# A hybrid attention layer on eight cores: steps grouped in twos, matmuls of the dense layers on both sides of the values product, input slabs laid out one after the other

## The chip, the cores and the metric

One Trainium2 chip, all 8 cores. Each core computes one of the 8 batch entries and nothing is exchanged between them. The metric is the device time of the slowest core in microseconds (us). A core has TensorE (PE; its weight loads are PEld in the profile), VectorE (DVE), ScalarE (ACT), GpSimd (POOL) and SyncE (SP). Matmul results land in PSUM, which has 8 banks of 128 x 512 float32. TensorE runs at 1.2 or 2.4 GHz, whichever is granted.

## The reference

```python
h = x @ w_in                                   # x: 2048 x 1024 a core, w_in: 1024 x 4608
qa, ka, va, za, qb, kb, vb, zb, ga, gb = jnp.split(h, IN_OFFSETS, axis=-1)
# mixer A: 8 heads of 64, 2 KV heads, |t-s| <= 128, ALiBi penalty, a sink logit per head
ya = windowed_sink_attention(qa, ka, va, sink_a)
ya = (ya * jax.nn.silu(za)) @ w_proj_a         # 512 -> 1024
# mixer B: 8 heads of 64, 2 KV heads, RMSNorm and rotary on q and k, dense softmax over 2048 keys
yb = blockwise_global_attention(axial_rope(rms_norm_heads(qb, qnorm_b)),
                                axial_rope(rms_norm_heads(kb, knorm_b)), vb)
yb = (yb * jax.nn.silu(zb)) @ w_proj_b
y = (sigmoid(ga + b_gate[:D]) * ya + sigmoid(gb + b_gate[D:]) * yb) @ w_out
return layer_norm(2 ** 0.25 * x + y, ln_g, ln_b)
```

## The kernel before

**Recording.** The kernel is written as a stream of operations. `Sched` puts every operation on its engine in the order in which it was recorded, and a wait stands before it for each operation of another engine that it depends on. So the order of the Python code is the order on each engine. All matmuls are recorded by the helper `mm` (line 257), activations by `act` (276), two-operand vector operations by `tt` (279), scalar-tensor-tensor by `stt` (282), DMAs by `dma` (286).

**Start.** `load_ws` brings the weights of qb, kb, va, vb, ka (`d_ws` into WS, whose memory the trace calls SZ) in 8 slices of 128 x 1024, `load_xt` the transposed x (`d_xT` into XT) in pieces; for the first 512 tokens x and weights come alternately, later ones wait for earlier ones to land. All are issued by GpSimd and turn float32 into bfloat16. Then 16 tiles of 128 tokens are projected, normed, rotated and transposed into QB and KB (`s_part`, `s_post`, `s_tr`), until some 85 us.

**The attention loop.** 16 items of mixer B (16 steps each: 512 queries of one head pair against 128 keys) and 16 of mixer A (3 steps each) are ordered in four windows, one for each 512 queries (`Q`). A `Step` has `scores` (matmuls of 64 rows in pairs, PS<-QB,KB or PS<-QA,KA, into a pair of the PSUM banks 0 to 3), `exp` (ScalarE, PT<-PS), for A steps `bias` (VectorE multiplies PT by a table, PT<-PT,BIASC), `pv` (values, PS<-PT,VX, 32 columns wide, four side by side, bank 4) and `ones` (row sums, PS<-PT,ONES, bank 5). `epilogue` multiplies the item's result by the silu gate (O<-PS,SZ); what it returns, `turn`, takes the sums from bank 5 (TR<-PS).

**The dense work.** Between the steps `pump(n)` issues n matmuls of the dense layers from the list `fill`; each is cut into four of 32 columns side by side while `tiled` is set (so 8 of them are a group of 32 matmuls in the trace). Kinds in the trace: PS<-XT,WROT (local queries QA, silu inputs Z, merge gates), PS<-SZ,WR (branch projections), PS<-WR,T (output projection). A group fills bank 6 or 7 in turn and is then evicted: merge gates by a tanh on ScalarE (G<-PS,CVH), Z by a tanh and a VectorE operation (SZ<-G,PS), projections by VectorE (G<-G,PS, of every two a sum T<-G), QA by a VectorE cast. In `add_p3` two gate groups (32 matmuls each) stand ahead of two projection groups (16 each). The share of a batch is what is left to do in the window divided by the batches left. `step_jobs` and `tick` issue small postponed VectorE work and weight DMAs, one at a time; `quiet` holds the jobs back.

**One iteration** of the loop takes one batch: two B steps, or one A step. It records the scores and exps of what comes two steps later, then `pv` of its own steps, then `ones` of up to four steps at once, then O, the bias of the next batches, TR, and all its dense matmuls. Buffers: 6 slots of PT, 2 of QA (`n % 2`), and the x tiles of the end are loaded into slots of T, QB and QA (`xslot`, `xrg`), token tile 15 after the loop, when the last reader of QA's slot 1 is done.

**The end.** After the loop, from about 551 us on, dense work for the last 512 tokens and the layer norm remain.

Of the kernel before, what the change touches and what calls it, by code (L numbers as in the profile page):

```python
# [8 lines left out]
F32 = mybir.dt.float32  # L9
# [161 lines left out]
def build_program():  # L171
    nc = bass.Bass("TRN2", target_bir_lowering=False)
    d_xT = nc.dram_tensor("xT", [4, 128, 4096], F32, kind="ExternalInput").ap()
    d_x = nc.dram_tensor("x", [SEQ, DM], F32, kind="ExternalInput").ap()
    d_ws = nc.dram_tensor("ws", [128, 8192], F32, kind="ExternalInput").ap()
    d_wg = nc.dram_tensor("wg", [7, 128, 4096], F32, kind="ExternalInput").ap()
    d_wpa = nc.dram_tensor("wpa", [128, 4096], F32, kind="ExternalInput").ap()
    d_wpb = nc.dram_tensor("wpb", [128, 4096], F32, kind="ExternalInput").ap()
    d_wo = nc.dram_tensor("wo", [128, 8192], F32, kind="ExternalInput").ap()
# [9 lines left out]
    with contextlib.ExitStack() as es:  # L189
# [11 lines left out]
        PT = sb("PT", [128, 6, 2, 512], BF16)  # L201
# [5 lines left out]
        QA = sb("QA", [128, 2, 4, 512], BF16)  # L207
# [27 lines left out]
        XB += [QBF[:, i, :] for i in range(3)] + [QAF[:, i, :] for i in range(2)]  # L235
# [59 lines left out]
        def load_ws(kc, after=()):  # L295
            dma("pool", WS[:, kc, :], d_ws[:, kc * 1024:(kc + 1) * 1024], [RG_SZ] + list(after), [("WS", kc)])

        def load_xt(n, k0, k1, after=()):
            dma("pool", XT[:, n, k0:k1, :], d_xT[n, :, k0 * 512:k1 * 512].rearrange("p (k t) -> p k t", t=512),
                list(after), [("XT", n, k) for k in range(k0, k1)])  # L300

        def wg_piece(g, slot, f):
            dma("pool", WROT[:, slot, f, :, :],
                d_wg[g, :, f * 1024:(f + 1) * 1024].rearrange("p (k c) -> p k c", c=128), [], [("W", slot, f)])
# [255 lines left out]
        def xrg(t):  # L560
            return {2: RG_B0, 3: RG_B1, 4: RG_B2, 5: RG_Q0, 6: RG_Q1}.get(xslot(t), RG_T)
# [124 lines left out]
        seq = [0, 1, 2] + [0, 3, 4, 5, 6, 1, 2] * 2 + [3, 4, 5, 6] * 2  # L686
# [52 lines left out]
        for c in range(4):  # L739
            add_qa(g_qa, c, 1)  # L740
# [14 lines left out]
        class Step:  # L755
            def __init__(self, it, kind, c, Q, idx, last):
# [4 lines left out]
                self.slot = k % 6  # L761
# [120 lines left out]
        weights = [1.0 for _ in all_b]  # L882
        left_b = [sum(x for x, (w, _) in zip(weights, all_b) if w == k) for k in range(4)]
# [25 lines left out]
        def window_fill(w):  # L909
# [4 lines left out]
            if w == 3:  # L914
                switch(RG_Q0)
                for t in range(9, 12):
                    background((lambda t: lambda: load_x(t))(t))
            if w < 3:
                add_qas(w + 1)
# [56 lines left out]
        started = 1  # L976
        carry = 0.0
        owed = []
        biased = set()
        for i, (w, bt) in enumerate(all_b):  # L980
            if i < len(closing):
                closing[i]()
            while started < len(all_b) and sum(len(b_) for _, b_ in all_b[i + 1:started]) < 2:
                start_batch(all_b[started][1])
                started += 1
            for st in bt:
                st.pv()
            owed.extend(bt)
            if len(owed) == 4 or bt[-1].last:
                for st in owed:  # L990
                    st.ones()
                owed.clear()
            if bt[-1].last:
                turn = epilogue(bt[-1].kind, bt[-1].c, bt[-1].Q)
            for k in (i + 1, i + 2):
                if k < len(all_b) and k not in biased and (k == i + 1 or not all_b[i + 1][1][-1].last):
                    biased.add(k)
                    for st in all_b[k][1]:
                        st.bias()
            if bt[-1].last:  # L1000
                turn()
# [4 lines left out]
            left_b[w] -= weights[i]
            pump(n_mm // 2)
            step_jobs()
            pump(n_mm - n_mm // 2)
            quiet[0] = any(k < len(all_b) and all_b[k][1][0].kind == "A" for k in (i + 1, i + 2))  # L1010
# [7 lines left out]
        switch(RG_Q1)  # L1018
        load_x(15)
# [26 lines left out]

def _const_tables():
# [58 lines left out]
```

How the kernel before makes its waits and increments, by code:

```python
        def run_stream(e, engobj):  # L116
            waited = {}
            def wait(semkey, sem, val):
                if waited.get(semkey, 0) >= val:
                    return
                waited[semkey] = val
                engobj.wait_ge(sem, val)
            for o in streams[e]:
                for d in o.deps:
                    p = ops[d]
                    if p.dma:
                        wait(("d",) + p.dsem, dsems[p.dsem[0]][p.dsem[1]], p.dval)
                    elif self._need_sync(p, o):
                        wait(("e", p.eng), esem[p.eng], p.cnt)
                if o.dma:
                    sem = dsems[o.dsem[0]][o.dsem[1]]
                    if o.dval > 16:
                        wait(("d",) + o.dsem, sem, o.dval - 16)
                    o.fn(engobj).then_inc(sem, 16)
                else:
                    ins = o.fn(engobj)
                    if o.signal:
                        ins.then_inc(esem[e], 1)
            if e in DMA_POOL:
                last = {}
                for o in streams[e]:
                    if o.dma:
                        last[o.dsem] = o.dval
                for k, v in last.items():
                    wait(("d",) + k, dsems[k[0]][k[1]], v)
```

## Time and profile before

| | |
|---|---|
| median of 3 runs | 631.74 us (631.27 to 701.59) |
| profiled execution | 632.53 us; span of its slowest core 630.8 us |
| spans of the 8 cores | 624.4 to 630.8 us, granted clock 0.986 to 0.990 |
| PE busy | 577.2 us, 91% of the span |
| PEld, DVE, ACT, POOL busy | 263.4, 375.7, 389.9, 124.2 us |
| chain that ended last | PE 80%, issue 5%, DVE 5%, ACT 4%, DMA 4% |

The profile is of core 4. Its span is first to last instruction; 1.7 us of the execution lie around it. Busy time of PE is the union of modelled matmul times; a matmul of 512 columns is shown with some 0.38 us although the next starts long before that, so a group's spacing (start to start) says more than its busy time, and a wait shows as an idle time that is about 0.18 us shorter than the spacing it adds.

### The profile page before, as it was taken

The page shows a single profiled execution, that of the slowest core. Times are in us where ns is not written, and L with a number is a line of the kernel's source. Part 1 is how long each engine was busy: PE and PEld are TensorE (multiplying, and loading weights), DVE is VectorE, ACT ScalarE, POOL GpSimd, SP SyncE. Part 2 cuts the span into 40 slices and gives each one's busy share as a digit, 9 for nine tenths or more (in the row PEclk, how much of TensorE's full clock was granted, in tenths as well). Part 3 has the DMA queues.
Part 4 walks back from the last instruction along what each step waited for, and adds up shares of the span by engine and source line. Part 5 has one row for each costly group of instructions (what it writes and reads, how often), then busy time and mean ns, then how long its engine had stood idle before and what let it go on. Part 6 is the DMA issues. An engine that isn't in the chain of part 4 may idle for free.

```text
span 630.8 us, 21781 instructions; the slowest of 8 cores (624.4 to 630.8 us)
## 1 busy us (share of the span) xinstructions
PE 577.2 (91%) x8451; PEld 263.4 (42%) x8464; DVE 375.7 (60%) x766; ACT 389.9 (62%) x515; POOL 124.2 (20%) x193
## 2 busy tenths in 40 slices
PE   2789988999999899999999999999999999999990
PEld 1256643334443434444444444444444444444440
DVE  3088871334665454447865776467577555697367
ACT  0055668888986767766857576767767787612210
POOL 3267643022011101111121111111111101021022
PEclk9889999999999999999999999999999999999996
DMA  8976906677246444343478247636962443169003
GB/s 132 167 113 104 148 16 129 107 103 119 66 61 110 59 65 66 43 66 52 58 113 171 35 86 131 107 52 123 171 163 36 104 67 53 19 171 161 3 15 120
DMA packets 26806, 58.14 MB, mean 92 GB/s; under 512 B 3024, under 2 KB 5200, under 8 KB 26448
## 3 DMA queue, kind: packets, MB, share of 16 engines
q0 software_dynamic: 21520, 39.36, 44.7%
q1 hardware_dynamic: 5184, 17.38, 8.1%
q8 instruction: 69, 1.13, 0.8%
q14 instruction: 33, 0.27, 0.2%
HBM read 86.65 MB, written 8.39 MB: 151 GB/s over the span
## 4 chain that ended last, share of the span: by engine, by line
PE 80%; issue 5%; DVE 5%; ACT 4%; DMA 4%; POOL 1%; DVEq 0%; ACTq 0%; POOLq 0%
PE PS L257 79%; ACT PT L276 3%; DMA SZ<-ws 3%; DVE QB L282 1%; DMA XT<-xT 1%; PE PS L421 1%; ACT G L276 1%; DVE STT L586 1%; DVE G L282 1%; DVE WR L279 0%; DVE QA L282 0%; POOL T L279 0%; POOL SM L279 0%; DVE TR L830 0%; ACT WR L276 0%
## 5 line engine op out<-in xcount | busy, mean ns | idle before, releaser
L276 ACT ACTIVATE PT<-PS 128x1024 bf16<-128x1024 f32 (+1 forms) x304 | 293.6, 1018 | 85.5 <-PE PS L257 84.7
L257 PE MATMUL PS<-XT,WROT 128*32 128x512 bf16 (+1 forms) x3174 | 220.2, 379 | 5.8 <-DVE G L282 3.7
L257 PEld LDWEIGHTS PS<-XT,WROT 128*32 128x32 bf16 (+1 forms) x3176 | 96.0, 97 | 88.7 <-issue 10.0
L286 POOL DMA_DIRECT2D WROT<-wg x100 | 53.5, 536 | 325.2 <-PE PS L257 317.2
L257 PE MATMUL PS<-PT,VX 128*32 128x512 bf16 (+3 forms) x1376 | 97.7, 358 | 1.2 <-ACT WR L276 0.7
L257 PE MATMUL PS<-QB,KB 64*128 64x512 bf16 x512 | 81.0, 381 | 7.1 <-ACT PT L276 6.4
L276 ACT ACTIVATE G<-PS,CVH 128x512 f32<-128x512 f32 x64 | 44.1, 689 | 60.4 <-PE PS L257 60.4
L282 DVE SCALAR_TENSOR_TENSOR G<-G,PS 128x512 f32<-128x512 f32 x64 | 43.0, 681 | 64.1 <-PE PS L257 62.3
L257 PE MATMUL PS<-SZ,XT 128*128 128x384 bf16 (+1 forms) x249 | 57.3, 374 | 16.0 <-DMA XT<-xT 15.7
L257 PE MATMUL PS<-SZ,WR 128*32 128x512 bf16 (+1 forms) x830 | 64.4, 379 | 2.6 <-ACT G L276 2.0
L257 PE MATMUL PS<-WR,T 128*32 128x512 bf16 (+1 forms) x734 | 60.7, 379 | 0.8 <-DVE SZ L282 0.5
L257 PE MATMUL PS<-PT,ONES 128*32 128x256 bf16 (+1 forms) x1216 | 47.3, 272 | 1.5 <-issue 1.5
L282 DVE SCALAR_TENSOR_TENSOR SZ<-G,PS 128x512 bf16<-128x512 f32 x32 | 21.9, 685 | 44.6 <-ACT G L276 22.8
L257 PEld LDWEIGHTS PS<-PT,VX 128*32 128x32 bf16 x1376 | 22.2, 94 | 59.1 <-issue 56.7
L257 PEld LDWEIGHTS PS<-QB,KB 64*128 64x128 bf16 x512 | 18.2, 93 | 66.4 <-issue 64.5
L279 DVE TENSOR_TENSOR O<-PS,SZ 128x512 f32<-128x512 f32 x32 | 22.0, 688 | 35.1 <-PE PS L257 34.9
L257 PEld LDWEIGHTS PS<-SZ,XT 128*128 128x128 bf16 x256 | 24.9, 102 | 38.9 <-issue 23.0
L257 PEld LDWEIGHTS PS<-PT,ONES 128*32 128x32 bf16 x1216 | 32.2, 97 | 16.9 <-issue 1.7
L257 PEld LDWEIGHTS PS<-SZ,WR 128*32 128x32 bf16 (+1 forms) x832 | 26.8, 97 | 28.0 <-issue 5.0
L279 POOL TENSOR_TENSOR WR<-WR 128x320 f32<-128x320 f32 x32 | 33.0, 1054 | 25.9 <-DVE WR L279 25.9
L257 PEld LDWEIGHTS PS<-WR,T 128*32 128x32 bf16 (+1 forms) x736 | 26.6, 97 | 27.0 <-issue 1.5
L279 POOL TENSOR_TENSOR SM<-SM,NHALF 128x1 f32<-128x1 f32 x16 | 12.3, 767 | 122.4 <-DVE SM L595 115.1
(68 smaller groups left out, 455.5 us busy)
## 6 DMA issues: line engine op xcount, KB each, us to landing
WROT<-wg POOLq DMA_DIRECT2D x100, 256.0 KB, 5.1
T<-x SPq DMA_DIRECT2D x8, 512.0 KB, 6.5
out<-T SPq DMA_DIRECT2D x8, 512.0 KB, 3.6
QB<-x SPq DMA_DIRECT2D x6, 512.0 KB, 5.7
out<-QB SPq DMA_DIRECT2D x6, 512.0 KB, 4.5
SZ<-ws POOLq DMA_DIRECT2D x8, 256.0 KB, 8.1
XT<-xT POOLq DMA_DIRECT2D x2, 1024.0 KB, 10.5
WR<-wo POOLq DMA_DIRECT2D x8, 256.0 KB, 7.0
```

The source lines that it names most:

```text
L257: s.op("pe", lambda e: e.matmul(out, lhsT=lhsT, rhs=rhs, start=start, stop=stop, skip_group_check=skip), reads=reads, writes=writes)
L276: s.op("act", lambda e: e.activation(out=out, in_=in_, func=func, **kw), reads=reads, writes=writes)
L279: s.op(eng, lambda e: e.tensor_tensor(out=out, in0=in0, in1=in1, op=op), reads=reads, writes=writes)
L282: s.op("dve", lambda e: e.scalar_tensor_tensor(out=out, in0=in0, scalar=scalar, in1=in1, op0=op0, op1=op1), reads=reads, writes=writes)
L286: s.op(eng, lambda e: e.dma_start(out=out, in_=in_), reads=reads, writes=writes, dma=True)
L421: s.op("pe", (lambda o_, i_: lambda e: e.transpose(o_, i_, IDENT[:]))(o_, i_), reads=[("QO", i), ("IDENT",), RG_W], writes=pk(bk))
L586: s.op("dve", lambda e: e.bn_stats(out=STT[:, st, 6 * h:6 * h + 6], in_=xh), reads=[("XB", i, h), rg], writes=[("STT", st, h)])
```

## The change

1. `batches` takes two steps at a time over the whole window, so an A item's third step shares a batch with the first of the next item. A window of 76 steps has 38 batches (before: 44).
2. One iteration: scores and exps of the next batch; half of the dense share; for each of its two steps `pv` and at once `ones`; O and TR if an item ends; the other half of the dense share; last the bias of the next batch. Where the first step of the batch ends an item, its `pv` and `ones` stand right behind the scores, then all the dense share, then the second step.
3. PT has 4 slots (6 before), QA 3 (2 before). The queries QA of 512 tokens are computed one window earlier: those of `Q` = 2 in window 0, of `Q` = 3 in window 1, none in window 2. One group of weights (4 DMAs of 256 KB) less is loaded. The x tile 15 is loaded at the start of window 3.
4. In HBM each slab of 128 x 1024 float32 that a weight DMA reads, and each pair of 512-token chunks of x, lies in one contiguous piece; before, its rows of 4 KB were 16 or 32 KB apart. The two large loads of x, contiguous before too, read 4 KB runs now.

```diff
+    d_xT = nc.dram_tensor("xT", [4, 4, 128, 1024], F32, kind="ExternalInput").ap()
+    d_ws = nc.dram_tensor("ws", [8, 128, 1024], F32, kind="ExternalInput").ap()
+    d_wg = nc.dram_tensor("wg", [7, 4, 128, 1024], F32, kind="ExternalInput").ap()
...
-        PT = sb("PT", [128, 6, 2, 512], BF16)
+        PT = sb("PT", [128, 4, 2, 512], BF16)
...
-        QA = sb("QA", [128, 2, 4, 512], BF16)
+        QA = sb("QA", [128, 3, 4, 512], BF16)
...
-            dma("pool", WS[:, kc, :], d_ws[:, kc * 1024:(kc + 1) * 1024], [RG_SZ] + list(after), [("WS", kc)])
+            dma("pool", WS[:, kc, :], d_ws[kc], [RG_SZ] + list(after), [("WS", kc)])
...
-        seq = [0, 1, 2] + [0, 3, 4, 5, 6, 1, 2] * 2 + [3, 4, 5, 6] * 2
+        seq = [0, 1, 2] + [0, 3, 4, 5, 6, 1, 2] + [3, 4, 5, 6, 1, 2] + [3, 4, 5, 6] * 2
...
         for c in range(4):
-            add_qa(g_qa, c, 1)
+            add_qa(g_qa, c, 1, False)
+        for c in range(4):
+            add_qa(g_qa, c, 2)
...
         def batches(steps):
             out, i = [], 0
             while i < len(steps):
-                n = 1 if steps[i].kind == "A" else 2
-                out.append(steps[i:i + n])
-                i += n
+                out.append(steps[i:i + 2])
+                i += 2
...
-            if w < 3:
-                add_qas(w + 1)
+            if w == 1:
+                add_qas(3)
...
+        def finish(st):
+            st.pv()
+            st.ones()
+            return epilogue(st.kind, st.c, st.Q) if st.last else None
+
+        def dense_part(n):
+            pump(n // 2)
+            step_jobs()
+            pump(n - n // 2)
...
+            after = all_b[i + 1][1] if i + 1 < len(all_b) else []
+            start_batch(after)
+            quiet[0] = any(st.kind == "A" for st in after)
...
+            if bt[0].last:
+                turn = finish(bt[0])
+                turn()
+                dense_part(n_mm)
+                for st in bt[1:]:
+                    finish(st)
+            else:
+                pump(n_mm // 2)
+                turn = [finish(st) for st in bt][-1]
+                if turn:
+                    turn()
+                step_jobs()
+                pump(n_mm - n_mm // 2)
+            for st in after:
+                st.bias()
+            quiet[0] = False
```

**How the instructions stand.** Every form of matmul occurs as often as before. TensorE goes over to score matmuls 163 times before and 152 times now. The rows that follow are the built programs' own, first TensorE in window 0 among B items, before (two iterations):

```order
L257 MATMUL PS<-QB,KB 128x512 x4
L257 MATMUL PS<-PT,VX 32x512 x8
L257 MATMUL PS<-PT,ONES 32x256 x16
L257 MATMUL PS<-XT,WROT 32x512 x16
L257 MATMUL PS<-QB,KB 128x512 x4
L257 MATMUL PS<-PT,VX 32x512 x8
L257 MATMUL PS<-XT,WROT 32x512 x12
L257 MATMUL PS<-QB,KB 128x512 x4
```

The same place now (one iteration and the next scores; a line number is one less there):

```order
L256 MATMUL PS<-QB,KB 128x512 x4
L256 MATMUL PS<-XT,WROT 32x512 x8
L256 MATMUL PS<-PT,VX 32x512 x4
L256 MATMUL PS<-PT,ONES 32x256 x4
L256 MATMUL PS<-PT,VX 32x512 x4
L256 MATMUL PS<-PT,ONES 32x256 x4
L256 MATMUL PS<-XT,WROT 32x512 x12
L256 MATMUL PS<-QB,KB 128x512 x4
```

The sums stand in every iteration instead of every other, and the dense share is 20 or 24 matmuls instead of 12 or 16, cut in two.

Second, TensorE at the first A item of window 1 now: after two A steps, the third A step shares a batch with a B step, and its values (32x384 and 32x128) follow the scores at once.

```order
L256 MATMUL PS<-QB,KB 128x512 x2
L256 MATMUL PS<-XT,WROT 32x512 x16
L256 MATMUL PS<-PT,VX 32x128 x4
L256 MATMUL PS<-PT,VX 32x384 x4
L256 MATMUL PS<-PT,ONES 32x256 x4
L256 MATMUL PS<-PT,VX 32x256 x8
L256 MATMUL PS<-PT,ONES 32x256 x4
L256 MATMUL PS<-XT,WROT 32x512 x4
L256 MATMUL PS<-SZ,WR 32x512 x16
L256 MATMUL PS<-QB,KB 128x512 x4
L256 MATMUL PS<-PT,VX 32x384 x4
L256 MATMUL PS<-PT,VX 32x128 x4
```

Third, VectorE at the same item, before:

```order
L279 TENSOR_TENSOR O<-PS,SZ 128x512
L279 TENSOR_TENSOR PT<-PT,BIASC 128x1024 x2
L830 STREAM_TRANSPOSE TR<-PS 128x256
L282 SCALAR_TENSOR_TENSOR G<-G,PS 128x512 x2
L279 TENSOR_TENSOR T<-G 128x512
L279 TENSOR_TENSOR PT<-PT,BIASC 128x1024
```

and now:

```order
L278 TENSOR_TENSOR O<-PS,SZ 128x512
L832 STREAM_TRANSPOSE TR<-PS 128x256
L278 TENSOR_TENSOR PT<-PT,BIASC 128x1024 x2
L839 RECIPROCAL D<-TR 128x16
L281 SCALAR_TENSOR_TENSOR G<-G,PS 128x512
L278 TENSOR_TENSOR PT<-PT,BIASC 128x1024
```

The bias of the first two A steps stands behind TR and no longer ahead of the iteration's evictions; that of the third stands directly behind the eviction of a projection group (G<-G,PS).

## Rows read from the trace of the kernel before

**Rows 1.** The page's first line: span and cores.

```profile
span 630.8 us, 21781 instructions; the slowest of 8 cores (624.4 to 630.8 us)
```

**Rows 2.** By stretch: busy us (instructions) of PE, PEld, DVE, ACT, POOL; PEclk, DMA share, GB/s.

```profile
98.00:190.00 92.00, 85.16 (x1412) 36.70 (x1408) 39.33 (x84) 78.25 (x92) 15.44 (x30) 1.00 0.60 102
190.00:300.00 110.00, 104.31 (x1836) 45.86 (x1832) 58.65 (x127) 74.95 (x87) 13.81 (x26) 1.00 0.46 65
300.00:456.00 156.00, 156.00 (x2762) 69.73 (x2754) 104.26 (x217) 109.97 (x128) 21.80 (x39) 1.00 0.60 104
456.00:551.00 95.00, 91.50 (x1590) 41.22 (x1582) 58.92 (x127) 69.94 (x79) 10.07 (x17) 1.00 0.40 76
```

**Rows 3.** Waits of PE from 98 to 190 us: total, times, longest.

```profile
PE PS L257 <- ACT PT L276: 6.2, 15, 1.1
```

**Rows 4.** Waits of PE from 190 to 300 us.

```profile
PE PS L257 <- DVE G L282: 2.8, 2, 1.7
PE PS L257 <- ACT G L276: 1.5, 2, 1.0
```

**Rows 5.** Timeline, window 0: start, duration, instruction, [idle before <-releaser].

```profile
128.17 3.88 ACT L276 ACTIVATE PT<-PS 128x1024 bf16<-128x1024 f32 x4 [0.75 <-PE PS L257]
...
129.58 0.39 PE L257 MATMUL PS<-QB,KB 64*128 64x512 bf16 x2
...
130.25 0.39 PE L257 MATMUL PS<-QB,KB 64*128 64x512 bf16 x2 [0.28 <-ACT PT L276]
```

**Rows 6.** Timeline of PE alone in window 2, where it never waits.

```profile
363.48 0.60 PE L257 MATMUL PS<-QB,KB 64*128 64x512 bf16 x4
364.02 0.62 PE L257 MATMUL PS<-PT,VX 128*32 128x512 bf16 x8
364.46 0.61 PE L257 MATMUL PS<-PT,ONES 128*32 128x256 bf16 x16
364.90 1.90 PE L257 MATMUL PS<-XT,WROT 128*32 128x512 bf16 x32
366.73 0.60 PE L257 MATMUL PS<-QB,KB 64*128 64x512 bf16 x4
```

**Rows 7.** Timeline, window 1: a gate group that ends behind the scores.

```profile
227.96 0.61 PE L257 MATMUL PS<-QB,KB 64*128 64x512 bf16 x4
...
228.50 1.94 ACT L276 ACTIVATE PT<-PS 128x1024 bf16<-128x1024 f32 x2 [0.73 <-PE PS L257]
...
229.16 1.04 PE L257 MATMUL PS<-SZ,WR 128*32 128x512 bf16 x16
...
230.32 0.69 ACT L276 ACTIVATE G<-PS,CVH 128x512 f32<-128x512 f32 x1
...
231.16 0.62 PE L257 MATMUL PS<-SZ,WR 128*32 128x512 bf16 x8 [0.97 <-ACT G L276]
```

**Rows 8.** Timeline, window 1: VectorE at the end of an item ahead of A.

```profile
211.73 0.69 DVE L279 TENSOR_TENSOR O<-PS,SZ 128x512 f32<-128x512 f32 x1 [4.54 <-PE PS L257]
...
212.34 1.34 DVE L279 TENSOR_TENSOR PT<-PT,BIASC 128x1024 bf16<-128x1024 bf16 x2
213.59 0.44 DVE L830 STREAM_TRANSPOSE TR<-PS 128x256 f32<-128x256 f32 x1
213.96 1.25 DVE L282 SCALAR_TENSOR_TENSOR G<-G,PS 128x512 f32<-128x512 f32 x2
...
214.75 0.61 PE L257 MATMUL PS<-XT,WROT 128*32 128x512 bf16 x8 [1.68 <-DVE G L282]
```

**Rows 9.** The chain that ended last, end of the start: start, us, what.

```profile
18.77 7.85 DMA XT<-xT
```

**Rows 10.** By stretch as in Rows 2: strided loads (first), contiguous loads of x (second).

```profile
18.00:27.00 9.00, 5.00 (x25) 2.09 (x24) 0.00 (x0) 0.00 (x0) 2.64 (x5) 0.96 1.07 155
...
34.00:45.00 11.00, 8.97 (x57) 5.28 (x58) 9.72 (x20) 5.97 (x19) 7.09 (x8) 0.84 0.74 117
```

**Rows 11.** Groups of instructions of PEld: line, names, count | busy us, mean ns | idle before.

```profile
L257 PEld LDWEIGHTS PS<-PT,VX 128*32 128x32 bf16 x1376 | 22.2, 94 | 59.1 <-issue 56.7
```

More of the change, by code:

```diff
@@ L303, in wg_piece @@
             dma("pool", WROT[:, slot, f, :, :],
-                d_wg[g, :, f * 1024:(f + 1) * 1024].rearrange("p (k c) -> p k c", c=128), [], [("W", slot, f)])
+                d_wg[g, f].rearrange("p (k c) -> p k c", c=128), [], [("W", slot, f)])
         bg = []
@@ L760, in __init__ @@
                 self.pair = 2 * (k % 2)
-                self.slot = k % 6
+                self.slot = k % 4
                 if kind == "B":
@@ L880, in build_program @@
         all_b = [(w, bt) for w, its in enumerate(windows) for bt in batches(make(its))]
-        weights = [1.0 for _ in all_b]
-        left_b = [sum(x for x, (w, _) in zip(weights, all_b) if w == k) for k in range(4)]
+        left_b = [sum(w == k for w, _ in all_b) for k in range(4)]
         def start_batch(bt):
@@ L982, in build_program @@
                 closing[i]()
[L983 to L1001, printed above, removed]
+            after = all_b[i + 1][1] if i + 1 < len(all_b) else []
+            start_batch(after)
+            quiet[0] = any(st.kind == "A" for st in after)
             rem = sum(len(f[1]) for f in fill) + (len(cur[0][1]) - cur[0][4] if cur[0] is not None else 0)
-            share = rem * weights[i] / left_b[w] + carry
+            share = rem / left_b[w] + carry
             n_mm = int(share)
             carry = share - n_mm
[L1006 to L1010, printed above, removed]
+            left_b[w] -= 1
+            if bt[0].last:
[14 more added lines that the diff above has]
+            quiet[0] = False
             tick()
@@ L1045, in _pack, with _slabs @@
     return np.ascontiguousarray(m.reshape(128, k * len(cols)))
+def _slabs(m):
+    return np.ascontiguousarray(m.reshape(128, -1, 1024).transpose(1, 0, 2))
 def _const_tables():
@@ L1075 @@
         groups.append(_cols(GA_ + 256 * g, 256) + _cols(GB_ + 256 * g, 256))
-    wg = np.stack([np.concatenate([_pack(w, g[128 * f:128 * f + 128]) for f in range(4)], axis=1) for g in groups], axis=0)
+    wg = np.stack([np.stack([_pack(w, g[128 * f:128 * f + 128]) for f in range(4)], axis=0) for g in groups], axis=0)
     rows = np.array(_pair_idx(0), dtype=np.int64)
     every = _cols(0, DM)
-    wpa = _pack(np.asarray(w_proj_a, np.float32)[0][rows], every)
-    wpb = _pack(np.asarray(w_proj_b, np.float32)[0][rows], every)
-    wo = _pack(np.asarray(w_out, np.float32)[0], every)
+    wpa = _slabs(_pack(np.asarray(w_proj_a, np.float32)[0][rows], every))
+    wpb = _slabs(_pack(np.asarray(w_proj_b, np.float32)[0][rows], every))
+    wo = _slabs(_pack(np.asarray(w_out, np.float32)[0], every))
     cvec = np.zeros((128, 20), np.float32)
```

43 lines of the change are left out of this document (18 added, 25 removed).

## The prediction

> **What bounds the kernel now.** I read first the page: TensorE is busy 91% of a span of 630.8 us [rows 1] and carries 80% of the chain. Then the busy time by stretch, to see where the other 9% lie [rows 2]. From 300 to 456 us TensorE has no idle time at all; from 98 to 190 us it is idle 92 - 85.16 = 6.8 us, from 190 to 300 us 5.7 us, from 456 to 551 us 3.5 us. Then the waits of TensorE: in the first stretch they are for the exps [rows 3], in the second for evictions by VectorE and by ScalarE's tanh [rows 4]. So there are two things to price: what a pass of the loop costs when nothing waits, and which waits go or come.
>
> Without waits [rows 6], start to start: four scores 0.54, eight values 0.44, sixteen sums 0.44, 32 dense matmuls 1.83 us. Values and sums both stream 1,024 columns in 0.44, so the scores (also 1,024) hold 0.1 too much, and the 32 dense ones (4,096 columns, 1.73 to 1.76) another 0.1 on their way to the scores. A visit to the scores costs about 0.2 us beside its streaming, and a dense matmul 0.054 us.
>
> **A wait costs more than its idle time.** In window 0 two scores start at 129.58 and the next two at 130.25 [rows 5]: 0.67 us, where 0.21 is streaming. 0.46 is lost and 0.28 is shown. I add 0.18 for each wait.
>
> **Window 0 (98 to 190 us).** Lost: 6.8 + 15 x 0.18 = 9.5 us. The mechanism: exps start 0.54 us after the scores begin (227.96 to 228.50 [rows 7]), two take 1.94, and the second pair of scores of the next iteration may start 0.14 us after the second exp has ended (128.17 + 1.94 = 130.11, then 130.25 [rows 5]). That second pair comes 0.27 us behind the first, so an iteration must last 0.54 + 1.94 + 0.14 - 0.27 = 2.35 us. Before, iterations without sums last 0.54 + 0.44 + 16 x 0.054 + 0.1 = 1.94 us and wait 0.4, those with sums last 2.38 and do not wait. Now each iteration has its own sums (0.22) and 20 or 24 dense matmuls: 0.54 + 0.44 + 0.22 + 1.08 + 0.1 = 2.38 us, or 2.60. That is just enough. A tanh behind the exps (0.69 in rows 7) does not fit wholly into the ScalarE gap of 2.38 - 1.94 = 0.44; I keep 2.2 us for that and for the window's ends. **-7.3 us**, between -9.5 (nothing waits) and -3 (each of some 16 tanhs costs its 0.25 more, and the beginning is as before).
>
> **Windows 1 to 3, what goes.** Lost now: 5.7 + 0 + 3.5 idle and some ten waits of 0.18, 11.0 us. From 190 to 300 us, 5.7 - 2.8 - 1.5 = 1.4 us are not for evictions; I keep 1.4 there and as much behind 456. The rest, 8.2 us, goes in its present form: rows 8 show VectorE doing O and both bias operations (212.34 to 213.68) ahead of the evictions, which TensorE waits 1.68 us for. Now the bias stands last. **-8.2 us**.
>
> **What comes in its place: tanhs behind exps.** Rows 7 show the mechanism. A pair of gate groups ends at 229.16, 0.2 us into the dense share; its tanh queues behind the exps and starts at 230.32; the second projection group, 16 matmuls later, needs that bank and starts at 231.16, which is 3.20 us after the scores began. From 300 to 456 us nothing waits, because the share is 32 there and groups end with iterations. The new share is 32 to 36 in windows 1 and 2, and 24 to 28 in window 3, in halves. Of the 24 gate pairs, I find in TensorE's order 8 that end inside the first half, behind the scores. If the group ends k matmuls into a half of 16, the second projection group stands at 0.54 + 0.86 + 0.66 + 0.054k = 2.06 + 0.054k, so it waits 1.14 - 0.054k. With k = 12, 8 in window 1, 16, 8, 4 in window 2, the same sum for halves of 12 in window 3 (0.70 and 0.92), and 1.2 where only one step stands between: 0.5 + 0.7 + 1.2 + 0.3 + 0.7 + 0.9 + 0.7 + 0.9. **+6.0 us**, between 3 (half of them already loosened by other waits) and 10.
>
> **And bias behind evictions.** A bias operation takes 0.67 [rows 8]. Values of an A item's first step are due at 0.54 + 0.86 = 1.40 us in the iteration, of its second at 1.73. O and TR of the item before start at about 2.06 and take 0.69 + 0.44 = 1.1 [rows 8], the two bias operations end at 4.5, that is 1.45 into the next iteration of 3.1: in time. An eviction that stands between them (0.65) costs 0.4; an eviction and the sum T<-G (1.3) cost 1.1. In VectorE's order I find four of the first and three of the second kind. One third step, the item shown in the second and third order above, has its values 0.54 us behind the scores, while the eviction of a group that ended with the last iteration and then its bias take 0.15 + 0.65 + 0.67: 1.0 us. With 0.5 in window 0 that is 1.6 + 3.3 + 1.0 + 0.5 = 6.4; waits overlap, I take four fifths. **+5.1 us**, between 1 and 12.
>
> **Fewer visits to the scores.** 163 - 152 = 11, each 0.2: **-2.2 us** (-2.4 to -1).
>
> **Values and sums in turns.** Values stand in 304 blocks instead of 176, sums in 304 instead of 80. Eight values take 0.44 where 1,024 columns at 2.4 GHz are 0.427, and the sums behind them 0.44 [rows 6]: a change of block holds 0.013 at most. 128 x 0.013: **+1.7 us**. A return from sums to values is nowhere in this trace. From below it costs nothing; from above as much as the way from dense work to scores, 0.1, that is 139 x 0.1 = 14 us. It is nearest to the way from values to sums, which shares all 128 rows with it, and I take that. A weight load of the values takes 94 ns [rows 11]. By the Trainium skill (TensorE: Matmul & The Clock Gate, The mechanism) a weight load overlaps with running matmuls only when the row group differs, which speaks against this change; by it each return would stand for a load, 139 x 0.094 = 13 us more. In rows 6, 16 sums with 16 weight loads on the same rows take 0.44 us, 27 ns each, so the trace does not agree.
>
> **The start.** The chain is DMA up to 18.77 + 7.85 = 26.6 us [rows 9]. Strided loads move 155 / 1.07 = 145 GB/s per unit of DMA share, the contiguous x 117 / 0.74 = 158 [rows 10], 9% more at most; the first is the start's slowest stretch, so I take a little over half of it, 5% of 25 us: **-1.2 us**, between 0 and -4 (the spread of the cores' spans, 624.4 to 630.8 [rows 1], is mostly laid down in the start). The Trainium skill (DMA: Bandwidth & Descriptors, Latency and other measured facts) shows a loss from row pitches of 512 KiB and more and says nothing of 16 or 32 KB; by it the start gains nothing and the sum is 1.2 us longer.
>
> **At nothing.** The queries computed a window earlier move 128 matmuls from window 2 to window 0; TensorE streams them in either. The load of x tile 15 stands ahead of the end's dense work in either case. Four weight DMAs less: nobody waits for them. Two PT slots less: a slot is written in the iteration after its sums, which stand ahead of it on TensorE anyway. The end has the same instructions.
>
> **Sum.** -7.3 - 8.2 + 6.0 + 5.1 - 2.2 + 1.7 - 1.2 = -6.1 us, on the execution's 632.5: 626.4. Median 631.7 lies 0.8 below the profiled time, so **625.6 us**.
>
> **Rivals.** (a) *The new waits hardly show*: ScalarE and VectorE find slack, since every wait of TensorE gives them time, and the start gains more. Then the gain is -7.3 - 8.2 + 3 + 1 - 2.2 + 1.7 - 3 = -15, 616.7 us. For it speaks that exps fill only 62% of ScalarE; against it that a tanh ready in the first half has two exps ahead whatever the load. 0.22. (b) *Lost alignment*: all tanh and bias waits at their upper bounds, 10 + 12 instead of 11.1, +10.9: 636 us, a wash. 0.16. (c) *Bias last on VectorE makes TensorE slower than before.* There are 29 batches with A steps. If VectorE's backlog at an iteration's end is one postponed operation more than I read, each waits a bias and an eviction, 1.3 us: 38 instead of 5.1, 658 us. It decides from 0.4 us a batch on (12 us is even, 0.85 is 2% slower). Against it: quiet holds jobs back there. 0.06. (d) *Block changes between sums and values cost a drain*: +14 - 0, 640 us; 0.05. (e) *The layout does nothing and window 0 still waits* (-3 instead of -7.3, start 0): 631 us, the change does not do what it is for; with my other terms. 0.08. My forecast, 620 to 631: 0.43.
>
> **Numbers.** Two per cent (619 and 644) is about what a measurement tells from no change. Below 619 lie (a)'s greater part and a little of mine: 0.2. Above 644 (c) and a tail of (b) and (d): 0.07. Range 614 to 636: from the middle of (a)'s lower side to (b).
>
> **What would show it.** Window 0: waits for exps under 2 us. Between 300 and 456 us: TensorE is no longer free of idle time, with waits for ScalarE's G and VectorE's PT, together 8 to 14 us over the loop. Start: the XT load lands before 26 us. Values blocks of four at 0.21 to 0.23 us each and sums at 0.11. Wrong I am if values behind sums start later than that, if waits for PT by bias exceed 10 us, or if the start changes by over 4 us.

## The result and the profile after

The changed kernel takes 632.76 us (median of 20 runs), the one before 631.25 (20 runs, taken beside them); the ratio is 1.0025, interval 1.0017 to 1.0032. It is slower by 1.5 us. The forecast of 625.6 had the wrong sign; the time lies in the range of 614 to 636 and within 2% of before, for which the prediction left a chance of 0.73, but above the 620 to 631 that it held likeliest (0.43).

The profiled execution took 632.42 us. Its page, first line [as rows 1]:

```profile
span 630.9 us, 21841 instructions; the slowest of 8 cores (628.3 to 630.9 us)
```

The cores lie closer together than in rows 1 (624.4 to 630.8), the slowest is where it was. Busy time by stretch, columns as in rows 2:

```profile
98.00:190.00 92.00, 86.61 (x1476) 38.37 (x1472) 42.12 (x92) 75.35 (x86) 13.10 (x25) 1.00 0.58 101
190.00:300.00 110.00, 104.68 (x1860) 46.60 (x1851) 59.75 (x132) 76.19 (x87) 13.65 (x26) 1.00 0.41 65
300.00:456.00 156.00, 151.58 (x2648) 66.44 (x2644) 100.88 (x213) 110.44 (x128) 19.31 (x34) 1.00 0.49 99
456.00:551.00 95.00, 90.70 (x1578) 39.92 (x1580) 56.45 (x120) 69.51 (x78) 11.23 (x19) 1.00 0.39 79
```

From 98 to 190 us TensorE is idle 5.4 us (6.8 before). From 300 to 456 us, where it had no idle time, it is idle 4.4 us. What it waits for over the span (total us, times, longest):

```profile
PE PS L256 <- DMA XT<-xT: 15.5, 5, 11.2
PE PS L256 <- DVE PT L278: 10.0, 12, 1.2
PE PS L256 <- ACT G L275: 4.5, 7, 1.1
PE PS L256 <- ACT PT L275: 2.1, 4, 0.6
...
PE PS L256 <- DVE G L281: 1.6, 3, 0.8
```

and the same view of before:

```profile
PE PS L257 <- ACT PT L276: 7.2, 17, 1.1
PE PS L257 <- DVE G L282: 4.3, 4, 1.7
...
PE PS L257 <- ACT G L276: 2.0, 3, 1.0
...
PE PS L257 <- DVE PT L279: 0.5, 2, 0.3
```

The waits for exps (ACT PT) and for evictions (DVE G) went, 7.8 us. Waits for the bias (DVE PT) came, 9.5 us, and for tanhs (ACT G), 2.5 us.

**By phase.** In the mean over the cores the first score matmul starts at 81.1 us (before 83.4). In the median the loop, from there to the first dense matmul of the end (PS<-XT,WROT), takes 468.8 (464.1), the end 79.4 (79.6). So the start gained 2.3 us and the loop lost 4.7. The next table has the median over the cores, from the first score matmul of mixer B in a window to that of the next (window 3: to the last sums). Windows 2 and 3 begin with an A item in all rows, so the scores of that item are counted with the window before; the sum over windows 1 to 3 is free of this.

| us | window 0 | 1 | 2 | 3 |
|---|---|---|---|---|
| before | 101.3 | 130.8 | 125.8 | 104.2 |
| after | 104.4 | 129.4 | 124.1 | 109.8 |
| after without bias | 101.1 | 123.8 | 121.7 | 105.5 |
| before without bias | 100.7 | 129.1 | 125.6 | 102.6 |
| bias in the middle | 102.9 | 125.5 | 122.9 | 107.5 |
| and gates in fours | 102.8 | 124.6 | 122.9 | 105.8 |

The 128 matmuls of queries that moved from window 2 to window 0 are worth 128 x 0.054 = 6.9 us in either.

### The profile page after: what moved, and what is told of

It is laid out like the page before. It is cut to its first block, busy times and chain, and to the rows that moved or that the text cites. A ratio compares the mean times of both kernels' runs of the same rounds, so it can differ in the third digit from the quotient of the medians.

```text
span 630.9 us, 21841 instructions; the slowest of 8 cores (628.3 to 630.9 us)
## 1 busy us (share of the span) xinstructions
PE 574.4 (91%) x8451; PEld 262.0 (42%) x8464; DVE 374.0 (59%) x766; ACT 390.5 (62%) x515; POOL 123.5 (20%) x189
## 4 chain that ended last, share of the span: by engine, by line
PE 79%; DVE 7%; issue 5%; DMA 5%; ACT 3%; POOL 1%; DVEq 0%; ACTq 0%; POOLq 0%
PE PS L256 78%; DMA SZ<-ws 3%; DMA XT<-xT 2%; ACT G L275 2%; ACT PT L275 2%; DVE PT L278 1%; DVE QB L281 1%; PE PS L421 1%; DVE G L281 1%; DVE STT L586 1%; DVE T L281 0%; DVE O L278 0%; DVE QA L281 0%; POOL T L278 0%; DVE TR L832 0%
## 5 line engine op out<-in xcount | busy, mean ns | idle before, releaser
L275 ACT ACTIVATE PT<-PS 128x1024 bf16<-128x1024 f32 (+1 forms) x304 | 292.9, 1016 | 99.9 <-PE PS L256 94.2
L256 PE MATMUL PS<-XT,WROT 128*32 128x512 bf16 (+1 forms) x3174 | 235.7, 380 | 1.8 <-DVE QB L281 0.6
L256 PEld LDWEIGHTS PS<-XT,WROT 128*32 128x32 bf16 (+1 forms) x3176 | 86.8, 96 | 100.5 <-issue 38.9
L256 PE MATMUL PS<-PT,VX 128*32 128x512 bf16 (+3 forms) x1376 | 110.5, 354 | 11.7 <-DVE PT L278 10.0
L285 POOL DMA_DIRECT2D WROT<-wg x96 | 51.4, 536 | 316.5 <-PE PS L256 312.0
L256 PE MATMUL PS<-PT,ONES 128*32 128x256 bf16 (+1 forms) x1216 | 86.7, 272 | 0.3 <-issue 0.3
L256 PE MATMUL PS<-SZ,WR 128*32 128x512 bf16 (+1 forms) x830 | 69.2, 381 | 6.0 <-ACT G L275 4.5
L256 PE MATMUL PS<-SZ,XT 128*128 128x384 bf16 (+1 forms) x249 | 55.2, 364 | 15.8 <-DMA XT<-xT 15.5
L256 PE MATMUL PS<-WR,T 128*32 128x512 bf16 (+1 forms) x734 | 64.1, 380 | 0.3 <-DVE T L278 0.2
L256 PEld LDWEIGHTS PS<-PT,VX 128*32 128x32 bf16 x1376 | 35.0, 96 | 54.4 <-issue 25.6
L278 DVE TENSOR_TENSOR WR<-PS,T 128x512 f32<-128x512 f32 (+1 forms) x64 | 26.8, 481 | 12.8 <-PE PS L256 12.7
```

The lines of the kernel that those rows point to most:

```text
L256: s.op("pe", lambda e: e.matmul(out, lhsT=lhsT, rhs=rhs, start=start, stop=stop, skip_group_check=skip), reads=reads, writes=writes)
L275: s.op("act", lambda e: e.activation(out=out, in_=in_, func=func, **kw), reads=reads, writes=writes)
L278: s.op(eng, lambda e: e.tensor_tensor(out=out, in0=in0, in1=in1, op=op), reads=reads, writes=writes)
L285: s.op(eng, lambda e: e.dma_start(out=out, in_=in_), reads=reads, writes=writes, dma=True)
```

## The experiments

Times are medians; ratios stand against the kernel before, in runs on the same chip.

**1. The slabs alone, in the kernel before.**

```diff
-    d_ws = nc.dram_tensor("ws", [128, 8192], F32, kind="ExternalInput").ap()
+    d_ws = nc.dram_tensor("ws", [8, 128, 1024], F32, kind="ExternalInput").ap()
...
-            dma("pool", WS[:, kc, :], d_ws[:, kc * 1024:(kc + 1) * 1024], [RG_SZ] + list(after), [("WS", kc)])
+            dma("pool", WS[:, kc, :], d_ws[kc], [RG_SZ] + list(after), [("WS", kc)])
```

(and so for xT, wg, wpa, wpb, wo)

> The kernel before with part 4 of the change alone (contiguous slabs). In the two profiles the first scores start at 80.8 to 85.4 us before (mean of the cores 83.4) and at 80.3 to 82.4 (mean 81.1) in the changed kernel. Theory 1, the slabs do that: 2 us off, 629 us, loop of 463.6 to 466.6 us as before. Rival, the start varies from run to run and the slabs do nothing: 631.3 us.

Measured: 627.57 us, ratio 0.9933 [0.9921, 0.9945], a gain of 4.2 us over 631.91.

**2. The changed kernel with the old layout**, the same edit backwards.

> The changed kernel with the old layout in HBM. If the slabs give 2 us, this takes 634.5 to 635 us, and the new loop alone costs 3.5 us against before. If they give nothing, 632.8 us, and the loop costs 1.5.

Measured: 636.38 us, 1.0079 [1.0064, 1.0094]. The slabs are worth 4.2 us in the old loop and 636.4 - 632.8 = 3.6 in the new one. The new loop alone makes the kernel 4.5 to 5 us slower: the slabs hid most of a loss. Both gains are larger than the 2 us expected.

Where the slabs gain can be read at the start, where x and the first weights arrive. TensorE of before (core 4), timeline:

```profile
26.76 2.40 PE L257 MATMUL PS<-SZ,XT 128*128 128x384 bf16 x6 [2.83 <-DMA XT<-xT]
...
30.89 3.19 PE L257 MATMUL PS<-SZ,XT 128*128 128x384 bf16 x16
```

and of the slabs alone (core 2):

```profile
25.94 1.29 PE L257 MATMUL PS<-SZ,XT 128*128 128x384 bf16 x6 [2.25 <-DMA XT<-xT]
...
28.72 3.19 PE L257 MATMUL PS<-SZ,XT 128*128 128x384 bf16 x16
```

On these two cores the last piece of x lands 0.8 us earlier, and the work up to the sixteen matmuls then takes 2.78 us instead of 4.13, most of it since the six matmuls behind the wait run at 1.29 us and not at 2.40: at the upper level of TensorE's clock (2.4 GHz) and not at the lower (1.2). Over the eight cores of each run (medians), the DMA engines move 155 GB/s from 18 to 27 us before and 165.5 with the slabs alone, and that piece lands at 26.6 and 25.4 us; in the changed kernel it is 150.5 GB/s and 26.8 us with the old layout, 164 and 25.2 with the slabs. From 18 to 34 us the granted clock is 0.89 on six of the eight cores of before and 1.00 on two; with the slabs it is 1.00 on seven (0.96 on one), in the changed kernel 1.00 on seven, and in the changed kernel with the old layout 0.79 to 0.89 on five. The loop is 463.5 to 463.8 us on all cores with the slabs alone, against 463.6 to 466.6 before: the other part of the 4.2 us. What holds some cores of before there is not shown; on the slowest core the waits of TensorE name 2.5 us of "issue" before, and none of note with the slabs alone.

**3. The bias between the halves of the dense share**, behind O and TR, in the changed kernel.

```diff
         def dense_part(n, after):
             pump(n // 2)
+            for st in after:
+                st.bias()
             step_jobs()
...
                 if turn:
                     turn()
+                for st in after:
+                    st.bias()
                 step_jobs()
                 pump(n_mm - n_mm // 2)
-            for st in after:
-                st.bias()
```

> The changed kernel with the bias operations of the next batch recorded between the two halves of the dense share (behind O and TR) instead of behind all of it. Theory A, the loss sits in values that wait for a bias behind evictions (PE waits for DVE PT 10.0 us in 12 waits, some 12 with what they hide): these fall to 3 us or less, evictions behind the bias cost 2 to 3 as they did before, 625 to 627 us. Theory B, it sits in tanhs behind exps (PE waits for ACT G 4.5 us) or in the blocks of four: no change, 632 to 633 us.

Measured: 624.43 us, 0.988 [0.9864, 0.9896]; 8.3 us less than the changed kernel. Its waits of TensorE:

```profile
PE PS L256 <- ACT G L275: 4.5, 7, 1.1
...
PE PS L256 <- DVE PT L278: 1.9, 3, 1.2
PE PS L256 <- DVE G L281: 1.9, 4, 0.7
```

The bias wait falls from 10.0 us (12 times) to 1.9 (3 times), all else stays within 0.4 us. One of the three that are left is the longest of the changed kernel (1.15 us, at 155 us), which is taken up again below. With 0.18 for each of the nine waits that is 8.1 + 1.6 = 9.7 us, of which 8.3 are found in the time.

**4 and 5. No bias**, in the changed kernel and in the kernel before (it leaves the bias out of the A steps).

```diff
-                if self.kind == "A":
+                if self.kind == "A" and False:
```

> The changed kernel without the bias operations (the A steps' probabilities are not multiplied by the ALiBi and window table). Theory A: all waits for DVE PT go, and evictions find VectorE free: 618 to 621 us. Theory B: 630 to 632 us, since no tanh comes earlier.

> The kernel before without the bias operations (the A steps' probabilities are not multiplied by the table). The changed kernel lost 14 us less without them. Theory A (the place of the bias at the end of an iteration is what costs): here the bias costs only the evictions behind it, 3 to 5 us: 626 to 628 us. Rival (the bias costs VectorE time wherever it stands): 12 us or more, 618 to 620 us.

Measured: 618.75 us, 0.9792 [0.9777, 0.9808], and 628.09, 0.9955 [0.9933, 0.9978]. The bias costs 14.0 us in the changed kernel and 2.9 in the kernel before (by the windows of the table 15.6 and 4.1). In the changed one, without it, TensorE still waits for the tanhs, 4.5 us in 7 waits as in run 3. So both mechanisms are there, and they are apart. Between run 3 and run 4 lie 5.7 us, of which the named waits show 2.4; the rest is open.

**6. A steps one at a time again**, else the changed kernel.

```diff
-                out.append(steps[i:i + 2])
-                i += 2
+                n = 1 if steps[i].kind == "A" else 2
+                out.append(steps[i:i + n])
+                i += n
```

> The changed kernel with one A step a batch, as before (176 visits to the scores instead of 152, 44 batches a window). If a visit costs 0.2 us as read, 24 visits cost 5 us; the bias has one operation instead of two at an iteration's end, which gives back some 4 of the 12 us: 633 to 635 us. If twos are what makes the bias late, it falls to 626 to 628 us.

Measured: 658.57 us, 1.0435 [1.0416, 1.0453]: a miss, 25.8 us more than the changed kernel where 2 or a gain was expected.

```profile
PE PS L256 <- DVE PT L278: 25.2, 20, 2.1
```

An iteration of one A step is shorter, and VectorE's chain from the end of the last iteration does not fit in it. Timeline of this kernel at 190 us:

```profile
189.37 0.34 PE L256 MATMUL PS<-QA,KA 64*128 64x384 bf16 x2
...
189.55 0.60 ACT L275 ACTIVATE G<-PS 128x512 f32<-128x512 f32 x1 [0.24 <-PE PS L256]
...
190.25 0.69 DVE L281 SCALAR_TENSOR_TENSOR SZ<-G,PS 128x512 bf16<-128x512 f32 x1 [1.99 <-ACT G L275]
...
190.85 0.69 DVE L278 TENSOR_TENSOR PT<-PT,BIASC 128x1024 bf16<-128x1024 bf16 x1
...
191.69 0.40 PE L256 MATMUL PS<-PT,VX 128*32 128x384 bf16 x8 [1.98 <-DVE PT L278]
```

Steps in twos are thus the part of the change that carries a bias placed last. (Visits to the scores: 176 instead of 152, 24 x 0.2 = 4.8 us of the 25.8.)

**7. All of the dense share behind the values**, else the changed kernel.

```diff
-                pump(n_mm // 2)
                 turn = [finish(st) for st in bt][-1]
                 if turn:
                     turn()
-                step_jobs()
-                pump(n_mm - n_mm // 2)
+                dense_part(n_mm)
```

> The changed kernel with all the dense share behind the values, none between scores and values. The bias of an A step is due 0.86 us earlier: theory A says some 12 batches wait 0.6 to 0.9 more, +8, and windows of B steps do not change: 638 to 642 us. If the half between scores and values only moves tanhs behind exps, it gains 2 to 3: 630 us.

Measured: 647.25 us, 1.025 [1.023, 1.0271]: 14.5 more than the changed kernel where at most 9 were expected.

```profile
PE PS L256 <- DVE PT L278: 19.2, 16, 2.1
```

**12. The same with the bias in the middle** (edit of run 3, then that of run 7).

> The kernel with the bias between the halves (624.4 us) and no dense work between scores and values: all of it behind the values, with the bias in its middle. With the bias last this cost 14 us (647.3 against 632.8). If the dense work ahead of the values is there to give the bias time, and the bias now comes half a share earlier, it costs 2 to 4 us: 626 to 629 us. If it has a worth of its own (exps of window 0), 630 or more.

Measured: 634.96 us, 1.0051 [1.0032, 1.0071]: 10.5 over run 3, as 14.5 over the changed kernel in run 7. TensorE waits 7.5 us for DVE PT (9 times; run 3: 1.9, 3) and 4.3 for DVE G (5; 1.9, 4). The half share between scores and values is worth 10 to 14 us in the new loop. Of the 10.5 us the longer waits for bias and evictions are 5.6 + 2.4 and 7 x 0.18, 9.3 us: without that half share the values come before VectorE has done its work.

**8. The kernel before with its bias moved last** in the iteration.

```diff
-            for k in (i + 1, i + 2):
-                if k < len(all_b) and k not in biased and (k == i + 1 or not all_b[i + 1][1][-1].last):
-                    biased.add(k)
-                    for st in all_b[k][1]:
-                        st.bias()
...
             pump(n_mm - n_mm // 2)
+            for k in (i + 1, i + 2):
+                ...
+                        st.bias()
```

> The kernel before with one thing of the change: the bias of the next batches recorded behind all the dense share of an iteration. Before, the bias costs 3 us in all (628.1 without it). Theory A, its place is the loss: values of A steps stand right behind the scores here, so some 24 of 35 iterations with A wait 0.5 to 1: 12 to 20 us more, 643 to 650 us. Rival, the late bias only hurts together with twos: 631 to 633 us.

Measured: 654.76 us, 1.0351 [1.0333, 1.0368], 22.4 more than before.

```profile
PE PS L257 <- DVE PT L279: 19.9, 15, 2.7
```

Against the 0.5 us (2 times) of before that is 19.4 us in 13 more waits; with 0.18 each 21.7, while the waits for evictions (DVE G) fall by 3.9; some 5 us of the 22.4 show in no wait. The clock is a part of them. All eight cores have these 15 waits with 19.8 to 19.9 us in all, but their loops, from the first scores to the last sums, last from 481.9 us (core 5, where the granted clock falls to its lower level once) to 489.6 (core 4, seven times). Behind the same wait of 1.92 us, 28 dense matmuls on core 4 and on core 5:

```profile
289.54 2.82 PE L257 MATMUL PS<-XT,WROT 128*32 128x512 bf16 x28
...
292.06 1.69 PE L257 MATMUL PS<-XT,WROT 128*32 128x512 bf16 x28
```

From 290 to 293 us the granted clock is 0.50 on core 4 and 1.00 on core 5. So the place of the bias alone does it, in the old loop too, by its waits and by what they do to the clock. (Expected were 643 to 650 us.) Runs 6 and 7 have such stretches in the loop too, none to two and one to three times a core, run 3 and the changed kernel none.

**9. Gate groups in fours** ahead of their projection groups, on top of run 3: the tanh of a gate group has more matmuls before its bank is wanted.

```diff
+                elif n < 3:
+                    fill.extend(g0 + g1 + p0 + p1)
```

> The changed kernel with the bias between the halves (624.4 us) and, in the windows, four gate groups ahead of four projection groups instead of two ahead of two. A tanh then has to be ready 16 matmuls later 12 times and not 24 times. If tanhs behind exps cost 6 us in this loop, half goes: 621 to 622 us. If not, 624 to 625; four projection groups in a row may cost VectorE waits of 0.3 each, +3.

Measured: 621.17 us, 0.9842 [0.9824, 0.9859], the fastest kernel here with all of the work: 1.6% faster than before.

```profile
PE PS L256 <- DVE G L281: 3.7, 6, 1.5
...
PE PS L256 <- ACT G L275: 0.6, 2, 0.3
```

The tanh waits fall by 3.9 us in 5 waits (4.8 with 0.18 each); 1.8 us in two more waits for evictions come (2.2). The rest, 2.6, agrees with the windows' sums, 458.8 and 456.1; the medians differ by 3.3.

**10. Two QA buffers again**, on top of run 3, with the queries computed one window ahead as before.

```diff
-        QA = sb("QA", [128, 3, 4, 512], BF16)
+        QA = sb("QA", [128, 2, 4, 512], BF16)
...
-            if w == 1:
-                add_qas(3)
+            if w < 3:
+                add_qas(w + 1)
```

> The kernel with the bias between the halves (624.4 us) and two QA buffers, so that the queries are computed as before, 128 dense matmuls a window later. Window 0 then has 17 dense matmuls an iteration instead of 21: 2.2 us where exps want 2.35. If that is the limit, some 20 iterations of B wait 0.15, +3 us: 627 to 628 us. If the dense work is only moved, 624 to 625 us.

Measured: 633.99 us, 1.0033 [1.0019, 1.0047]: 9.6 over run 3, more than either theory said. Window 0 takes 102.2 us where 102.9 - 6.9 = 96.0 would be due, so 6.2 of the 9.6 are there. Timeline of window 0, its dense share now 16 or 20:

```profile
120.65 0.60 PE L256 MATMUL PS<-XT,WROT 128*32 128x512 bf16 x8
...
121.19 0.85 PE L256 MATMUL PS<-QB,KB 64*128 64x512 bf16 x4
...
121.73 1.94 ACT L275 ACTIVATE PT<-PS 128x1024 bf16<-128x1024 f32 x2 [0.23 <-PE PS L256]
```

The four scores last 0.85 us and not 0.61: their second pair waits 0.24 for the exps, inside the group, where the view of waits counts little of it. On the profiled core, from 95 us on, 12 of the 29 groups of four in this window are stretched so, in run 3 one of 29; the difference is 2.8 us. Exps are short of time again once the share is 16; waits for bias (0.9 more), a tanh (0.6) and "issue" (0.7) make up part of the rest. The third buffer thus helps to pay the sums of window 0. Windows 1 to 3 hold another 2.7 us. A part is the clock: on five of the eight cores, the slowest among them, it falls to its lower level behind a wait of 2.2 us for an eviction at some 351 us, and the 20 dense matmuls that follow take 2.39 us (core 2) where they take 1.27 on core 1, whose clock stays up. The remainder is open (one weight group more is loaded).

**11. Items in the order B, A** in windows 1 to 3, on top of run 9.

```diff
-            windows.append([(kd, c, Q) for c in range(4) for kd in "AB"])
+            windows.append([(kd, c, Q) for c in range(4) for kd in "BA"])
```

> The kernel of gates in fours (621.2 us) with the items of windows 1 to 3 in the order B, A, B, A, so that two A items stand side by side only in window 0 (before: also in window 1). Each such pair costs 2 to 4 us of bias and O waits in window 0, so 619 us if it costs as much in window 1; 621 to 622 if other alignments decide.

Measured: 624.68 us, 0.9875 [0.9858, 0.9891], 3.5 over run 9: a miss. From each window's own first scores, which are those of an A item in run 9 and of a B item here, windows 1 and 2 gain 0.6 us each and window 3 loses 3.4. TensorE's waits there show one of 1.9 us for O; on six of the eight cores the granted clock also falls to its lower level at some 540 us. The rest is open.

## Why the prediction was right or wrong

**Window 0, right.** Forecast -7.3. Without bias the changed kernel takes 101.1 - 6.9 = 94.2 us, 7.1 less than before (6.5 less than before without bias). TensorE's waits for exps over the span are 2.1 us in 4 where 7.2 in 17 stood; two of the four, 1.1 us, lie behind 98 us (mark: under 2). Run 10 shows the condition from its other side: at a share of 16 the scores wait for exps again.

**Tanhs behind exps, right.** Forecast +6.0 for 8 gate pairs (its terms add up to 5.9); there are 7 waits, 4.5 + 7 x 0.18 = 5.8 us. One, timeline of the changed kernel [as rows 7]:

```profile
363.27 0.61 PE L256 MATMUL PS<-QB,KB 64*128 64x512 bf16 x4
...
365.63 0.69 ACT L275 ACTIVATE G<-PS,CVH 128x512 f32<-128x512 f32 x1
...
366.47 0.61 PE L256 MATMUL PS<-SZ,WR 128*32 128x512 bf16 x8 [0.53 <-ACT G L275]
```

The bank is free 366.47 - 363.27 = 3.20 us after the scores began, the figure of rows 7.

**Waits that go, visits: the sum agrees, the terms are not shown.** In windows 1 to 3 the forecast without the new bias was -8.2 + 6.0 and some three quarters of -2.2 and +1.7: -2.6. Without bias these windows take 351.0 us; before, less the 6.9 of queries, 353.9: -2.9. But the kernel before without its bias takes 357.3 - 6.9 = 350.4 there. So against an old loop that has no bias either, the new loop gains nothing in these windows (+0.6), and the -2.9 is the price that the old bias had.

**Values and sums in turns, cheaper than forecast.** Timeline of TensorE, changed kernel:

```profile
149.23 0.39 PE L256 MATMUL PS<-PT,VX 128*32 128x512 bf16 x4
...
149.45 0.28 PE L256 MATMUL PS<-PT,ONES 128*32 128x256 bf16 x4
...
149.56 0.39 PE L256 MATMUL PS<-PT,VX 128*32 128x512 bf16 x4
...
149.78 0.28 PE L256 MATMUL PS<-PT,ONES 128*32 128x256 bf16 x4
```

Values stand 0.22 us, sums 0.11 from start to start; the four matmuls of a block run side by side, and 512 and 256 columns at 2.4 GHz are 0.213 and 0.107. Over all such blocks the excess is 0.002 to 0.003 us, so the 128 more blocks of values cost under 1 us instead of 1.7. Rival (d) is out. The sentence of the Trainium skill (TensorE: Matmul & The Clock Gate, The mechanism) that a load overlaps only when the row group differs does not hold here: between blocks of the same rows no load shows. The same section also lets a load run ahead if it goes to the background weight buffer; the trace does not contradict that.

**The start, mechanism right, size off.** Forecast -1.2. The slabs give 3.6 and 4.2 us of time, and the first scores come 1.8 us (run 1) and 3.3 us (run 2 against the changed kernel) earlier in the mean over the cores. The rate was read well: 5% were taken, 7% and 9% are there, and the last piece of x lands 1.2 and 1.6 us earlier. The step that failed took this as the only gain. What came with it is the clock. In the old layout it falls to its lower level at some time from 21 to 29 us on 11 of 16 cores (before and run 2), with the slabs on 1 of 16 (run 1 and the changed kernel); TensorE's longest wait for x behind 18 us is 4.2 us there and 2.3 here. On the two cores compared above the clock makes most of 1.35 us. That the shorter wait is what keeps the clock up is not shown: see the last section. The other part is the slowest core's loop (463.6 us instead of 466.6), which the forecast had at nothing and which stays unexplained. The matmuls on the last piece of x start at 25.30 us in the changed kernel (mark: before 26) and last 1.29.

**Bias behind evictions, the step that made the sign wrong.** Forecast +5.1, between 1 and 12. Measured 14.0 by run 4, 10.0 us of idle time in 12 waits and 2.2 for their 0.18 each. Run 3 takes 8.3 off by moving it alone. Sorted by what stands on VectorE directly ahead of the bias, each wait with its 0.18:

| us | forecast | in the changed kernel |
|---|---|---|
| window 0 (in the trace each time the eviction of a Z, SZ<-G,PS) | 0.5 | 3.6 (3 waits) |
| windows 1 to 3, one eviction (in the trace again of a Z) | 1.6 (4) | 3.1 (3) |
| windows 1 to 3, operations of the layer norm | 0 | 0.9 (1) |
| windows 1 to 3, eviction and sum T<-G | 3.3 (3) | 3.4 (4) |
| the third step behind an eviction | 1.0 (1) | 1.2 (1) |
| sum | 6.4, of which 5.1 taken | 12.2 |

So the term was mis-sized at the evictions of Z, 6.7 us instead of 2.1, at one place that it did not have (0.9), and by letting only four fifths of the sum stand (1.3); 1.8 us of the 14.0 show in no wait. The forecast counted the postponed operation as one that starts when the iteration ends. The eviction of a Z does not: its tanh on ScalarE comes first. Timeline of window 2:

```profile
440.60 0.60 ACT L275 ACTIVATE G<-PS 128x512 f32<-128x512 f32 x1 [0.60 <-PE PS L256]
...
441.30 0.69 DVE L281 SCALAR_TENSOR_TENSOR SZ<-G,PS 128x512 bf16<-128x512 f32 x1 [0.56 <-ACT G L275]
...
441.91 1.28 DVE L278 TENSOR_TENSOR PT<-PT,BIASC 128x1024 bf16<-128x1024 bf16 x2
442.74 0.40 PE L256 MATMUL PS<-PT,VX 128*32 128x128 bf16 x8 [1.00 <-DVE PT L278]
```

From the tanh's start, 0.18 us into the iteration, to the values are 2.1 us: tanh, eviction and bias, where the forecast had one eviction and one bias. In one of the six places the tanh itself waits behind two exps:

```profile
151.46 1.73 ACT L275 ACTIVATE PT<-PS 128x1024 bf16<-128x1024 f32 x2 [0.83 <-PE PS L256]
...
153.07 0.60 ACT L275 ACTIVATE G<-PS 128x512 f32<-128x512 f32 x1
...
153.77 0.69 DVE L281 SCALAR_TENSOR_TENSOR SZ<-G,PS 128x512 bf16<-128x512 f32 x1 [1.40 <-ACT G L275]
...
154.38 1.16 DVE L278 TENSOR_TENSOR PT<-PT,BIASC 128x1024 bf16<-128x1024 bf16 x2
155.21 0.40 PE L256 MATMUL PS<-PT,VX 128*32 128x384 bf16 x8 [1.15 <-DVE PT L278]
```

VectorE was idle 1.40 us with the bias queued behind the eviction. This wait does not come from the bias standing last: in run 3 the same eviction is still ahead of the bias, and the 1.15 us stay. Where the projection's eviction and the sum T stand ahead, both fall behind the next scores, as the forecast said:

```profile
279.47 0.61 PE L256 MATMUL PS<-QA,KA 64*128 64x384 bf16 x8
279.71 0.65 DVE L281 SCALAR_TENSOR_TENSOR G<-G,PS 128x512 f32<-128x512 f32 x1
...
280.46 0.69 DVE L278 TENSOR_TENSOR T<-G 128x512 bf16<-128x512 f32 x1
281.07 1.29 DVE L278 TENSOR_TENSOR PT<-PT,BIASC 128x1024 bf16<-128x1024 bf16 x2
...
281.90 0.40 PE L256 MATMUL PS<-PT,VX 128*32 128x128 bf16 x8 [0.85 <-DVE PT L278]
```

This kind had been counted at 1.1 and costs 0.85 + 0.18 here. VectorE's order was thus read for what stands ahead, not for when that can start. "Values of an A item's first step are due at 1.40 us" is right; "in time" is not where a tanh feeds the eviction. Rival (c) had the place of the bias as its mechanism, at 1.3 us a batch and 658 us; at 14.0 / 29 = 0.5 us a batch it passed the point of 0.4 from which it decides. Its time is nearly reached by the old loop with the bias last (run 8, 654.8) and by single A steps (run 6, 658.6), its 38 us are not. The marks said as much: waits for ScalarE's G and for PT 4.5 + 10.0 = 14.5 us instead of 8 to 14, and for PT at the limit of 10. (Against rival (a)'s point: 62% is the busy time of all of ScalarE's work; exps alone are 293.6 us, 47%.)

With measured terms the sum is -7.1 - 2.9 + 14.0 - 3.6 = +0.4 us, or +2.0 with the 15.6 of the windows for the bias; measured +1.5.

## What to carry to other kernels

An operation that is moved behind others on an in-order engine costs what the last of them waits for, not what they last: follow the chain through the other engine (exp, tanh, eviction, bias) before calling it "in time". A change of several parts is best run part by part: here slabs (-4), the third buffer (up to 9.6) and the half share ahead of the values (10 to 14) paid, and one part, the bias put last, took more than the loop gained; put in the middle, with the gates in fours, the same change is 1.6% faster instead of 0.25% slower. A wait's place in the view of waits understates it by 0.18 us, and one inside a group of matmuls hardly appears there.

## What the runs showed of the hardware

**Row pitch in HBM.** Slabs of 128 rows of 4 KB, contiguous instead of 16 or 32 KB apart, are worth 3.6 and 4.2 us of 632 (runs 1 and 2). Runs 1 and 2 change all of these loads together, and the two large loads of x read shorter runs than before, so the share of each is not known. DMA issues of the weights of the loop's dense work, us to landing in the median, changed kernel and then before:

```profile
WROT<-wg POOLq DMA_DIRECT2D x96, 256.0 KB, 3.9
```

```profile
WROT<-wg POOLq DMA_DIRECT2D x100, 256.0 KB, 5.1
```

With the loop left as it was the fall is from 5.1 to 3.9 us (run 1) and from 4.6 to 3.9 (run 2 against the changed kernel). The loads of the first weights (SZ<-ws), which queue behind one another at the start, land no sooner after their issue: 8.1 and 7.8 us, 8.2 and 8.1. The Trainium skill (DMA: Bandwidth & Descriptors, Latency and other measured facts) tells of a loss from a pitch of 512 KiB on; here there is one far below it.

**The clock behind a wait.** On core 4 of before the granted clock fell to its lower level at the end of the 2.83 us without matmuls that end at 26.76, and the six matmuls took 2.40 us; on core 0 of the same execution a wait of 2.78 us at nearly the same place was followed by 1.29 for the six. In run 8 the same wait of 1.92 us was followed by the lower level on core 4 and by the upper on core 5. A wait of one length is not enough to tell whether the clock falls. What a fall costs can be read from run 8, whose cores have nearly the same waits: 489.6 - 481.9 = 7.7 us for six more, some 1.3 us each (an estimate from these two cores).
